# New orders of work on five engines in the mixing stage of a two-layer streaming encoder

## The chip, the cores and the metric

The kernel runs on one core of a Trainium2 chip. The metric is the device time of one execution in microseconds (us). The kernel before took 1371.34 us in the median of 3 runs (1369.79 to 1372.0).

## The reference

Two layers of a hybrid encoder on 320 rows (256 of a prompt, 64 of a sample with caches), 1024 wide, in float32:

```python
for l in range(DEPTH):
    x = x + 0.5 * swiglu(rmsnorm(x, norm_ffn1[l]), w_ffn1_gate[l], w_ffn1_up[l], w_ffn1_down[l])
    m, st = token_mix(rmsnorm(x, norm_mix[l]), w_in[l], ..., w_out[l], ...)
    x = x + m
    x = x + 0.5 * swiglu(rmsnorm(x, norm_ffn2[l]), w_ffn2_gate[l], w_ffn2_up[l], w_ffn2_down[l])
```

`token_mix` multiplies with `w_in` (3848 columns), and splits the columns among three groups of heads: a gated delta rule (short causal convolution, keys and queries scaled to unit norm, a unit lower triangular system solved for each chunk), attention in a band with a bias by relative position, and retention with rotary positions. Their outputs are joined and go through `w_out`. The outputs are the rows and the new states of each group.

## The kernel before, in words

Weights come from HBM in units of 1 MB at most. Each unit is split into two float32r parts whose sum is the weight: ACT makes `whi`, DVE makes `wlo` as the rest. PE then multiplies three times (`hh,whi`, `hl,whi`, `hh,wlo`) into one bank, 128 rows by 320 columns at a time. In the FFN stages PE does nothing else.

In the mixing stage the 16 units of `w_in` (numbered 0 to 15, unit 2 a narrow tail) and two of the four of `w_out` are cut into quarters (step `part:u:q`, 12 matmuls; for `w_out` steps `proj`, 6 matmuls), and between the quarters PE does the small work of the three groups of heads. Four lists of steps, `PE_WORK`, `ACT_WORK`, `DVE_WORK` and `POOL_WORK`, hold the order of each engine, written out by hand; each layer runs through the same lists. An engine takes its steps strictly in this order, and waits on semaphores for what a step needs. So a step that isn't ready holds up all behind it.

The steps that this document speaks of, for the row tiles t = 0, 1 (128 rows of the prompt) and 2 (the 64 rows of the sample):

- `hi:u:c`, `lo:u:c` (lines 1207 and 1613): ACT's and DVE's half c of the split of unit u. PE's first quarter needs half 0, its third quarter half 1.
- `out:u` (L1775, L1777, L1794): DVE moves the result of unit u out of its bank, once PE has done the unit's last quarter.
- `btok:t` on PE turns keys and values of tile t (L848), `btv:t` on ACT copies them out (L1489, L1490), and `oB:0` on PE multiplies with them (L1105, L1108). `pT`, `pTv` (L848, L1510) do the same with the probabilities.
- `G:t` on PE (L843) multiplies keys with keys, `kd:t` on DVE (L1845) takes their diagonal, `kn` on ACT (L1418 to L1420) takes the norms from it with `Ln` and `Exp`, `lm:t` on ACT (L1414) the decay masks with `Exp`, and `U:t`, `W:t` on DVE (L1853, L1857 to L1859) the start of the triangular solve.
- `Y:t:s` and `Z:t:s` on PE (L995, L1017) are its products, level s = 2, 4, 8, ... by level, each in 32x32 pieces; `y:t:s`, `z:t:s` on DVE (L1863; L1872, L1873) take them out. A `Z` needs the `y` before it, a `Y` the `z`.
- `sA`, `sB` on PE (L1073, L1075; L1082, L1084) are attention scores of two heads, `sAv`, `sBv` on DVE (L1921, L1923; L1931) take them out, `mx` (L1937) takes the maxima. `conv` on DVE (L1800) and `tap` on ACT (L1378) are the convolution, `silu` on ACT (L1382) its activation. `qq`, `kt`, `QK` and the rest follow the same pattern.

All small work of PE goes through four banks in turn: the n-th small step of the list uses bank n mod 4, and waits until the step four places ahead of it in the list has been taken out. A new order thus also says anew which step waits for which copy.

ACT holds one table of functions at a time. `Silu` needs another than `Ln` and `Exp`. Where a listed step needs the common table of `Ln` and `Exp` and the last step used `Silu`, the kernel puts a load of that table ahead of the step and of its waits:

```python
if kind in ("silu", "zs", "gs"):
    table = "silu"
elif kind in ("rstd", "gx", "ed", "eD", "lm", "rno", "ex", "crn") and table != LN_EXP:
    act.preload_act_table_set(LN_EXP)
    table = LN_EXP
```

Of the kernel before, what the change touches and what calls it, by code (L numbers as in the profile page):

```python
# [93 lines left out]
PE_WORK = work("""
part:0:0 bkc part:0:1 stat part:0:2 part:0:3 part:1:0 part:1:1 part:1:2 part:1:3 tail sA:0 part:3:0 part:3:1 ba
part:3:2 sB:0 part:3:3 sA:1 part:4:0 part:4:1 sB:1 part:4:2 part:4:3 part:5:0 dcol part:5:1 part:5:2 D:1 part:5:3 D:0
part:6:0 part:6:1 part:6:2 part:6:3 btok:0 part:7:0 pT:0 part:7:1 D:2 pT:1 part:7:2 G:2 part:7:3 part:8:0 G:1 btok:1
G:0 part:8:1 part:8:2 part:8:3 part:9:0 part:9:1 btok:2 part:9:2 oB:0 part:9:3 Y:2:2 Y:0:2 Z:0:2 Y:1:2 sB:2 Z:2:2 sB:3
part:10:0 sA:2 sA:3 Y:2:4 part:10:1 Z:1:2 Y:0:4 kt:0 part:10:2 Y:1:4 Z:0:4 part:10:3 Z:2:4 part:11:0 part:11:1 pT:2
Y:0:8 Z:1:4 pT:3 part:11:2 part:11:3 Y:2:8 QK:2 Y:1:8 Z:0:8 oB:1 Y:0:16 QK:0 Z:1:8 QK:1 Z:2:8 Z:0:16 part:12:0  # L100
part:12:1 Y:1:16 part:12:2 part:12:3 part:13:0 Z:1:16 Y:2:16 Y:0:32 part:13:1 Y:1:32 part:13:2 Z:0:32 Z:2:16 Z:1:32
part:13:3 part:14:0 cqk:0 cqx:0 Y:2:32 ctok:0 Y:0:64 part:14:1 Y:1:64 R:0 oC:0 cqk:1 cqx:1 Z:1:64 Z:0:64 vt:0
part:14:2 ctok:1 vt:2 vn:0 part:14:3 Su:0 vt:1 o:0 kS:1 oC:1 R:1 ctok:2 part:15:0 on:0 lc vn:1 part:15:1 part:15:2
part:15:3 cqk:2 cqx:2 kS:2 o:1 oC:2 Z:2:32 proj:0:0 cm:0 on:1 cm:1 proj:1:0 vn:2 cv:0 R:2 cv:1 kt:1 o:2 proj:0:1 kt:2
proj:1:1 on:2 proj:0:2 Su:1 proj:1:2 proj:0:3 proj:1:3 proj:1:4 proj:0:4 proj:0:5 proj:0:6 proj:1:5 proj:1:6 proj:0:7
proj:1:7 Su:2
""")
ACT_WORK = work("""
hi:1:0 rstd hi:1:1 bkv hi:2:0 hi:3:0 hi:3:1 hi:4:0 hi:4:1 gx tap:2 hi:5:0 hi:5:1 hi:6:0 hi:6:1 tap:3 ex:0 ex:1 hi:7:0
hi:7:1 silu:2 silu:3 eD:1 hi:8:0 hi:8:1 tap:0 pTv:0 btv:0 eD:2 pTv:1 hi:9:0 btv:1 hi:9:1 kn lm:1 lm:2 lm:0 hi:10:0  # L110
hi:10:1 btv:2 tap:1 tap:4 oBv:0 silu:0 silu:1 hi:11:0 qq:0 qq:1 ex:2 ed hi:11:1 ex:3 ktv:0 hi:12:0 pTv:2 pTv:3 hi:12:1
hi:13:0 oBv:1 swap:0 hi:13:1 tap:5 swap:1 hi:14:0 hi:14:1 y:0:32 y:1:32 as:1 as:0 z:0:32 z:1:32 as:2 y:2:32 hi:15:0
y:0:64 silu:4 y:1:64 silu:5 oCv:0 vtv:0 hi:15:1 vnv:0 vtv:2 Suv:0 vtv:1 osq:0 oCv:1 hi:16:0 sh:0 qq:2 rno:0 hi:16:1
sh:1 lcv gs vnv:1 hi:17:0 hi:17:1 zs osq:1 oCv:2 z:2:32 rno:1 csq:0 csq:1 vnv:2 crn:0 crn:1 sh:2 osq:2 ktv:1 sh:3
rno:2 sh:4 sh:5 sh:6 hx ktv:2 sh:7
""")
DVE_WORK = work("""
lo:1:0 out:0 lo:1:1 lo:2:0 lo:3:0 out:1 lo:3:1 out:2 lo:4:0 g1 lo:4:1 g2 out:3 sAv:0 sAv:1 conv:2:0 conv:2:1 lo:5:0
sBv:0 lo:5:1 out:4 sBv:1 mx:0 lo:6:0 conv:3:1 ndc lo:6:1 out:5 conv:3:0 pr:0 lmx:0 lo:7:0 lmx:1 out:6 lo:7:1 conv:0:0
lo:8:0 conv:0:1 kd:2 lmx:2 lo:8:1 kd:1 kd:0 lo:9:0 lo:9:1 out:7 U:1 out:8 U:0 U:2 W:1 W:2 W:0 lo:10:0 y:2:2 y:0:2  # L120
conv:1:0 z:0:2 z:2:2 y:1:2 sBv:2 conv:1:1 sBv:3 sAv:2 y:2:4 lo:10:1 sAv:3 mx:1 z:1:2 y:0:4 lo:11:0 out:9 y:1:4 z:0:4
pr:1 lo:11:1 z:2:4 conv:4:0 y:0:8 lo:12:0 out:10 z:1:4 y:2:8 aT:2 y:1:8 z:0:8 lo:12:1 y:0:16 aT:0 z:1:8 aT:1 out:11
z:2:8 rotv:0 lo:13:0 y:1:16 conv:4:1 z:0:16 out:12 lo:13:1 z:1:16 rotv:1 y:2:16 lo:14:0 conv:5:0 conv:5:1 z:2:16 cqv:0
lo:14:1 cqw:0 ctv:0 out:13 Rv:0 cqv:1 z:0:64 qs:1 cqw:1 z:1:64 ctv:1 qd:1 lo:15:0 kSv:1 oq:0 Rv:1 qs:2 ctv:2 lo:15:1
out:14 lo:16:0 lo:16:1 og:0 out:15 cqw:2 cqv:2 qd:2 lo:17:0 kSv:2 oq:1 lo:17:1 cmv:0 cmv:1 og:1 zg:0 cg:0 gg:0 Rv:2
oq:2 cg:1 gg:1 zg:1 og:2 zg:2 lx Suv:1 res:0 Suv:2
""")
# [1928 lines left out]
```

How the kernel before makes its waits and increments, by code:

```python
            def open_bank(pe, key):  # L432
                k, n = use(key)
                if n:
                    pe.wait_ge(drained[k], n)
# [4 lines left out]
            def wait_filled(eng, key):  # L441
                k, n = use(key)
                eng.wait_ge(filled[k], n + 1)
# [1 line left out]
            def wait_drained(eng, key):  # L445
                k, n = use(key)
                eng.wait_ge(drained[k], n + 1)
# [15 lines left out]
            def do(self, ins, name=None):  # L463
                if name is None:
                    self.done += 1
                    ins.then_inc(self.step, 1)
                    self.eng.wait_ge(self.step, self.done)
                    return
                self.counts[name] = self.counts.get(name, 0) + 1
                ins.then_inc(marks[name], 1)
                self.eng.wait_ge(marks[name], self.counts[name])
# [1 line left out]
            def drain(self, ins, key):  # L473
                k, n = USE[key]
                ins.then_inc(drained[k], 1)
                self.eng.wait_ge(drained[k], self.layer * BANK_USES[k] + n + 1)
# [35 lines left out]
            def load(layer, u, src):  # L512
                sp.wait_ge(lo_done, layer * UNITS + u + 1)
                n = src.shape[1] * src.shape[2]
                dst = raw[:, u % RAW, 0:n].rearrange("p (k c) -> p k c", k=src.shape[1])
                sp.dma_start(dst, src).then_inc(landed[u % RAW], 16)
# [4 lines left out]
            def first_unit(src):  # L522
                sp.wait_ge(lo_done, 1)
                for c, there in ((0, first_there), (1, landed[0])):
                    k = slice(c * KD // 2, (c + 1) * KD // 2)
```

## Time and profile before

| | us |
|---|---|
| median of 3 runs | 1371.34 |
| the profiled execution's own time | 1371.87 |
| its span, first to last instruction | 1370.1 |
| what lies around the span | 1.77 |
| PE busy in the span | 1351.1 (99%) |
| DVE busy | 815.0 (59%) |
| ACT busy | 653.7 (48%) |
| mixing stage of layer 0 | about 253 to 442 of the span |
| mixing stage of layer 1 | about 922 to 1111 of the span |

PE counts as busy from a matmul's start to its modelled end, so a bound engine shows 99%, and what it loses is seen in its idle time and in the granted clock of a stretch. Times below are us from the span's start. A row of the timeline merges instructions of one line that follow each other; a float32 matmul of the small steps is two records in it, a turn of a tile one.

### The profile page before, as it was taken

To read this page: it belongs to the slowest core of one execution; us is meant where nothing else is said; L and a number is where in the kernel's file an instruction comes from. 1 tells how busy PE (TensorE), PEld (TensorE's weight loads), DVE (VectorE), ACT (ScalarE), POOL (GpSimd) and SP (SyncE) were. 2 spreads that over 40 slices of the span, in tenths; PEclk is the share of its full clock that TensorE was granted. 3 is DMA by queue.
4 is the path that set the end of the run, shared out by engine and by line. 5 is a ranking of instruction groups with operands and counts; after the bars stand their busy time and mean duration, and the time that the engine had idled before them with its cause. 6 is when DMAs were issued, how large, how long until landed. Compare 5 with 4: busy or idle time off the path is not lost.

```text
span 1370.1 us, 25567 instructions
## 1 busy us (share of the span) xinstructions
PE 1351.1 (99%) x10657; PEld 1314.9 (96%) x10657; DVE 815.0 (59%) x1026; ACT 653.7 (48%) x832; POOL 124.4 (9%) x186
## 2 busy tenths in 40 slices
...
GB/s 201 238 153 153 124 130 149 169 110 93 94 73 142 154 143 146 151 115 150 168 188 180 147 152 119 152 143 158 120 83 95 93 133 154 152 142 135 124 145 77
DMA packets 228028, 190.13 MB, mean 139 GB/s; under 512 B 6109, under 2 KB 225670, under 8 KB 227942
## 3 DMA queue, kind: packets, MB, share of 16 engines
...
q10 hardware_dynamic: 248, 0.27, 0.1%
q14 instruction: 29, 0.24, 0.1%
...
## 4 chain that ended last, share of the span: by engine, by line
PE 93%; DVE 3%; ACT 2%; issue 0%; DMA 0%; POOL 0%; DVEq 0%; SPq 0%; ACTq 0%; POOLq 0%
PE psum L741 23%; PE psum L743 23%; PE psum L742 23%; PE psum L898 5%; PE psum L900 4%; PE psum L899 4%; PE psum L843 2%; PE psum L848 1%; PE psum L923 1%; PE psum L925 1%; PE psum L924 1%; DMA tok<-in_x_sample 0%; ACT lm L1414 0%; DVE Vn L1857 0%; PE psum L1017 0%
## 5 line engine op out<-in xcount | busy, mean ns | idle before, releaser
L1195 ACT ACTIVATE whi<-raw 128x2048 fp32r<-128x2048 f32 (+1 forms) x154 | 260.7, 1693 | 533.3 <-PE psum L743 527.8
L741 PE MATMUL psum<-hh,whi 128*128 128x320 f32 x1408 | 437.2, 311 | 3.5 <-DVE wlo L1596 3.2
L1596 DVE TENSOR_TENSOR wlo<-raw,whi 128x2048 fp32r<-128x2048 f32 (+1 forms) x154 | 310.8, 2018 | 217.8 <-ACT whi L1195 217.7
L742 PE MATMUL psum<-hl,whi 128*128 128x320 f32 x1408 | 436.2, 310 | 0.0
L743 PE MATMUL psum<-hh,wlo 128*128 128x320 f32 x1408 | 436.2, 310 | 0.0
L741 PEld LDWEIGHTS psum<-hh,whi 128*128 128x128 f32 x1408 | 265.4, 188 | 5.4 <-DVE wlo L1596 3.4
L742 PEld LDWEIGHTS psum<-hl,whi 128*128 128x128 f32 x1408 | 265.4, 188 | 0.1
L743 PEld LDWEIGHTS psum<-hh,wlo 128*128 128x128 f32 x1408 | 265.3, 188 | 0.0
L741 PE MATMUL psum<-act_hi,whi 128*128 128x320 f32 x704 | 217.9, 309 | 0.0
L742 PE MATMUL psum<-act_lo,whi 128*128 128x320 f32 x704 | 217.4, 309 | 0.0
L743 PE MATMUL psum<-act_hi,wlo 128*128 128x320 f32 x704 | 217.4, 309 | 0.0
L898 PE MATMUL psum<-hh,whi 128*128 128x320 f32 x480 | 157.2, 327 | 0.0
L899 PE MATMUL psum<-hl,whi 128*128 128x320 f32 x480 | 149.1, 311 | 0.0
L900 PE MATMUL psum<-hh,wlo 128*128 128x320 f32 x480 | 149.0, 310 | 0.0
L742 PEld LDWEIGHTS psum<-act_lo,whi 128*128 128x128 f32 x704 | 132.4, 188 | 0.0
L741 PEld LDWEIGHTS psum<-act_hi,whi 128*128 128x128 f32 x704 | 132.4, 188 | 0.0
L743 PEld LDWEIGHTS psum<-act_hi,wlo 128*128 128x128 f32 x704 | 132.4, 188 | 0.0
L898 PEld LDWEIGHTS psum<-hh,whi 128*128 128x128 f32 x480 | 91.0, 189 | 4.9 <-issue 2.1
L899 PEld LDWEIGHTS psum<-hl,whi 128*128 128x128 f32 x480 | 91.1, 190 | 1.1 <-issue 1.0
L900 PEld LDWEIGHTS psum<-hh,wlo 128*128 128x128 f32 x480 | 90.9, 189 | 0.0
L1667 DVE TENSOR_TENSOR gs<-psum,rstd 128x640 f32<-128x640 f32 x44 | 36.3, 825 | 85.1 <-PE psum L743 78.2
L1207 ACT ACTIVATE whi<-raw 128x1024 fp32r<-128x1024 f32 x64 | 67.8, 1060 | 36.3 <-PE psum L900 24.7
(350 smaller groups left out, 1416.8 us busy)
## 6 DMA issues: line engine op xcount, KB each, us to landing
...
```

The costliest lines, as they stand in the source:

```text
L741: pe.matmul(out, wh, hi[:, k0 + k, :], start=start and k == 0, stop=False)
L742: pe.matmul(out, wh, lo[:, slot[k] if slot else k0 + k, :], start=False, stop=False)
L743: mm = pe.matmul(out, wl, hi[:, k0 + k, :], start=False, stop=stop and k == nk - 1)
L843: mm = pe.matmul(bank[0:L, h * width:(h + 1) * width], lhs(h), rhs(h), start=True, stop=True)
L848: return pe.transpose(out, src, C("ident", n, n))
L898: pe.matmul(out, wh, hh[:, k, :], start=k == 0, stop=False)
L899: pe.matmul(out, wh, hl[:, k, :], start=False, stop=False)
L900: mm = pe.matmul(out, wl, hh[:, k, :], start=False, stop=k == KD - 1)
L1195: ins = A(whi[:, slot_of(u), 0:n], raw[:, u % RAW, 0:n], ACT.Copy)
L1207: ins = A(whi[:, slot_of(u), cols], raw[:, u % RAW, cols], ACT.Copy)
L1596: V.tensor_tensor(wlo[:, s, 0:n], raw[:, u % RAW, 0:n], whi[:, s, 0:n].bitcast(F32), ALU.subtract).then_inc(lo_done, 1)
L1667: me.do(V.tensor_tensor(gs[:, :, :], psum[:, 2 * f:2 * f + 2, 0:T], rows_of(2), ALU.mult), "gate_normed")
```

## The change

All four lists get a new order. The same steps are done, each once, on the same engines. Of the tables one line in PE's list and one in ACT's, as they were and as they are:

```diff
 PE_WORK = work("""
-part:0:0 bkc part:0:1 stat part:0:2 part:0:3 part:1:0 part:1:1 part:1:2 part:1:3 tail sA:0 part:3:0 part:3:1 ba
...
+part:0:0 part:0:1 bkc stat part:0:2 part:0:3 part:1:0 part:1:1 part:1:2 part:1:3 sA:0 tail part:3:0 sB:0 part:3:1 ba
...
 ACT_WORK = work("""
-hi:7:1 silu:2 silu:3 eD:1 hi:8:0 hi:8:1 tap:0 pTv:0 btv:0 eD:2 pTv:1 hi:9:0 btv:1 hi:9:1 kn lm:1 lm:2 lm:0 hi:10:0
...
+ex:1 silu:2 hi:7:1 silu:3 hi:8:0 pTv:0 tap:0 eD:2 btv:0 silu:0 hi:8:1 pTv:1 hi:9:0 hi:9:1 kn lm:1 lm:2 lm:0 hi:10:0
...
-                    elif kind in ("rstd", "gx", "ed", "eD", "lm", "rno", "ex", "crn") and table != LN_EXP:
+                    elif kind in ("rstd", "gx", "ed", "eD", "lm", "kn", "rno", "ex", "crn") and table != LN_EXP:
                         act.preload_act_table_set(LN_EXP)
```

`kn` joins the steps that load the common table ahead of themselves. In the old order `kn` followed `eD:2`, with that table already there; in the new one `silu:0` stands between, and each layer's list makes two table loads more (29 in the program, 25 before). One line less in the file makes every line number of the kernel after smaller by one.

On PE, in each layer, from the last turn of keys and values (`btok:2`) to the second level of the solve. Before (L848 is `btok:2`, L898 opens a quarter, L1105 and L1108 are `oB:0`, L995 are `Y`, L1017 `Z`, L1082 and L1084 `sB:3`):

```order
L848 MATMUL psum<-cst,bk 64x128
L848 MATMUL psum<-cst,bv 64x128
...
L898 MATMUL psum<-hh,whi 128x320
...
L1105 MATMUL psum<-pT,btv 64x128
...
L1108 MATMUL psum<-kt,btv 64x64
L898 MATMUL psum<-hh,whi 128x320
...
L995 MATMUL psum<-Vn,U 32x32 x24
L1017 MATMUL psum<-Vn,tmp 32x32 x16
L995 MATMUL psum<-Vn,U 32x32 x16
L1017 MATMUL psum<-Vn,Ysb 32x32 x8
L1082 MATMUL psum<-ck,bq 64x128 x2
L1084 MATMUL psum<-bk,bq 64x64 x2
```

In the kernel after, the same place on PE:

```order
L847 MATMUL psum<-cst,bk 64x128
L847 MATMUL psum<-cst,bv 64x128
...
L1104 MATMUL psum<-pT,btv 64x128
...
L1107 MATMUL psum<-kt,btv 64x64
L994 MATMUL psum<-Vn,U 32x32 x24
L1016 MATMUL psum<-Vn,tmp 32x32 x16
L897 MATMUL psum<-hh,whi 128x320
...
L994 MATMUL psum<-Vn,U 32x32 x16
L1081 MATMUL psum<-ck,bq 64x128 x2
L1083 MATMUL psum<-bk,bq 64x64 x2
L1016 MATMUL psum<-Vn,Ysb 32x32 x8
```

The quarter `part:9:2` now stands ahead of `btok:2`, and `part:9:3` behind `Z:0:2`: five small steps follow each other where quarters lay between them.

On DVE, the place where it prepares the solve. Before (L1775 and L1777 are `out`, L1853 is `U`, L1857 to L1859 are `W`):

```order
L1853 TENSOR_TENSOR U<-psum,lm 128x512
L1775 TENSOR_TENSOR up<-psum,rstd 128x2x256
L1777 TENSOR_TENSOR up<-psum,rstd 128x2x64
L1853 TENSOR_TENSOR U<-psum,tmp 128x512
L1853 TENSOR_TENSOR U<-psum,lm 64x256
L1857 SCALAR_TENSOR_TENSOR Vn<-U,cst 32x128 x4
L1858 TENSOR_TENSOR Vn<-Vn,cst 128x128
L1859 STREAM_TRANSPOSE Vn<-Vn 128x128
```

In the kernel after:

```order
L1774 TENSOR_TENSOR up<-psum,rstd 128x2x256
L1776 TENSOR_TENSOR up<-psum,rstd 128x2x64
L1852 TENSOR_TENSOR U<-psum,lm 128x512
L1856 SCALAR_TENSOR_TENSOR Vn<-U,cst 32x128 x4
L1857 TENSOR_TENSOR Vn<-Vn,cst 128x128
L1858 STREAM_TRANSPOSE Vn<-Vn 128x128
L1852 TENSOR_TENSOR U<-psum,tmp 128x512
L1852 TENSOR_TENSOR U<-psum,lm 64x256
```

`out:8` has moved ahead of `U:1`, and `W:1` stands right behind `U:1`, ahead of `U:0`.

## Rows read from the trace of the kernel before

**Rows 1.** The page: its span, and the busy time of each engine
```profile
span 1370.1 us, 25567 instructions
...
PE 1351.1 (99%) x10657; PEld 1314.9 (96%) x10657; DVE 815.0 (59%) x1026; ACT 653.7 (48%) x832; POOL 124.4 (9%) x186
```

**Rows 2.** The page: the chain that ended last, by engine
```profile
PE 93%; DVE 3%; ACT 2%; issue 0%; DMA 0%; POOL 0%; DVEq 0%; SPq 0%; ACTq 0%; POOLq 0%
```

**Rows 3.** Windows: stretch, its length, busy us per engine (instructions), granted clock, DMA
```profile
253.00:330.00 77.00, 77.00 (x547) 72.32 (x545) 60.22 (x134) 45.60 (x81) 15.26 (x29) 1.00 0.45 137
330.00:350.00 20.00, 17.11 (x373) 15.23 (x370) 17.30 (x40) 11.24 (x21) 1.35 (x7) 0.91 0.19 55
350.00:442.00 92.00, 91.82 (x1108) 83.39 (x1108) 69.20 (x122) 69.04 (x128) 9.58 (x12) 1.00 0.29 90
999.00:1019.00 20.00, 17.13 (x370) 15.25 (x370) 17.19 (x40) 11.14 (x21) 1.35 (x7) 0.91 0.18 55
```

**Rows 4.** Timeline of PE: start us, us, line, tile, [idle before <- releaser]
```profile
316.37 0.27 PE L848 MATMUL psum<-cst,bk 128*128 128x128 f32 x1
...
322.83 0.31 PE L900 MATMUL psum<-hh,wlo 128*128 128x320 f32 x1
322.98 0.34 PE L898 MATMUL psum<-hh,whi 128*128 128x320 f32 x1
...
326.86 0.27 PE L848 MATMUL psum<-cst,bv 128*64 128x128 f32 x1
...
328.82 0.32 PE L1105 MATMUL psum<-pT,btv 128*64 128x128 f32 x1
...
331.96 0.71 PE L995 MATMUL psum<-Vn,U 32*32 32x32 f32 x48
333.64 0.45 PE L1017 MATMUL psum<-Vn,tmp 32*32 32x32 f32 x32 [0.96 <-DVE tmp L1863]
...
335.99 0.69 PE L1082 MATMUL psum<-ck,bq 64*64 64x128 f32 x4 [1.32 <-DVE Vn L1873]
...
344.01 0.66 PE L848 MATMUL psum<-cst,qkv 128*128 128x128 f32 x4 [0.29 <-DVE prob L1923]
...
346.74 0.35 PE L995 MATMUL psum<-Vn,U 32*32 32x32 f32 x20 [0.31 <-DVE Vn L1873]
```

**Rows 5.** Windows of the stretch right after the idle time of PE
```profile
335.99:336.83 0.84, 0.84 (x8) 0.72 (x9) 0.66 (x3) 0.00 (x0) 0.00 (x0) 0.50 0.00 0
336.83:339.10 2.27, 2.27 (x10) 2.27 (x9) 2.13 (x5) 0.00 (x0) 0.00 (x0) 0.51 0.01 4
```

**Rows 6.** Timeline of DVE, same layer
```profile
323.61 0.69 DVE L1775 TENSOR_TENSOR up<-psum,rstd 128x512 f32<-128x512 f32 x1
...
325.27 0.69 DVE L1853 TENSOR_TENSOR U<-psum,tmp 128x512 f32<-128x512 f32 x1 [0.64 <-ACT tmp L1414]
...
326.44 1.24 DVE L1857 SCALAR_TENSOR_TENSOR Vn<-U,cst 32x128 f32<-32x128 f32 x4
...
331.62 1.23 DVE L1613 TENSOR_TENSOR wlo<-raw,whi 128x1024 fp32r<-128x1024 f32 x1
...
333.20 0.29 DVE L1863 TENSOR_TENSOR tmp<-psum,cst 128x128 f32<-128x128 f32 x1
...
340.84 0.29 DVE L1921 SCALAR_TENSOR_TENSOR prob<-psum,bias 128x128 f32<-128x128 f32 x1 [1.28 <-PE psum L1075]
...
346.95 1.22 DVE L1613 TENSOR_TENSOR wlo<-raw,whi 128x1024 fp32r<-128x1024 f32 x1
```

**Rows 7.** Timeline of ACT, same layer
```profile
310.04 0.22 ACT L1511 ACTIVATE kt<-psum 64x64 f32<-64x64 f32 x1
...
319.38 0.30 ACT L1418 ACTIVATE gt<-gt,cst 128x12 f32<-128x12 f32 x1 [0.42 <-DVE U L1845]
...
327.80 0.38 ACT L1490 ACTIVATE btv<-psum 64x256 f32<-64x256 f32 x1
...
331.06 1.28 ACT L1382 ACT_TABLE_LOAD   x1
```

More of the change, by code:

```diff
@@ L94 @@
 PE_WORK = work("""
-part:0:0 bkc part:0:1 stat part:0:2 part:0:3 part:1:0 part:1:1 part:1:2 part:1:3 tail sA:0 part:3:0 part:3:1 ba
[L96 to L104, printed above, removed]
@@ L105 @@
-proj:1:1 on:2 proj:0:2 Su:1 proj:1:2 proj:0:3 proj:1:3 proj:1:4 proj:0:4 proj:0:5 proj:0:6 proj:1:5 proj:1:6 proj:0:7
-proj:1:7 Su:2
+part:0:0 part:0:1 bkc stat part:0:2 part:0:3 part:1:0 part:1:1 part:1:2 part:1:3 sA:0 tail part:3:0 sB:0 part:3:1 ba
+part:3:2 part:3:3 sA:1 part:4:0 sB:1 part:4:1 part:4:2 part:4:3 part:5:0 dcol part:5:1 part:5:2 D:1 part:5:3 D:0
+part:6:0 part:6:1 btok:0 part:6:2 part:6:3 pT:0 part:7:0 part:7:1 pT:1 D:2 part:7:2 part:7:3 G:2 G:1 part:8:0 btok:1
+G:0 part:8:1 part:8:2 part:8:3 part:9:0 part:9:1 part:9:2 btok:2 oB:0 Y:2:2 Y:0:2 Z:0:2 sB:2 part:9:3 Y:1:2 sB:3 Z:2:2
@@ new lines @@
+part:10:0 sA:2 sA:3 Z:1:2 part:10:1 part:10:2 Y:2:4 part:10:3 Y:0:4 kt:0 Y:1:4 Z:0:4 Z:2:4 part:11:0 part:11:1 Y:0:8
+pT:2 pT:3 part:11:2 Z:1:4 Y:2:8 QK:2 Z:0:8 Y:1:8 part:11:3 oB:1 QK:0 Y:0:16 Z:1:8 QK:1 Z:2:8 Z:0:16 part:12:0 Y:1:16
+part:12:1 part:12:2 Z:1:16 Y:2:16 part:12:3 Y:0:32 part:13:0 part:13:1 Y:1:32 Z:0:32 part:13:2 Z:2:16 Z:1:32 part:13:3
+part:14:0 cqk:0 cqx:0 ctok:0 Y:2:32 part:14:1 Y:0:64 Y:1:64 R:0 oC:0 cqk:1 cqx:1 vt:0 Z:1:64 Z:0:64 part:14:2 vt:2
+ctok:1 vn:0 part:14:3 Su:0 vt:1 o:0 kS:1 oC:1 part:15:0 R:1 ctok:2 vn:1 on:0 part:15:1 lc part:15:2 part:15:3 cqk:2
@@ L107 @@
+cqx:2 kS:2 Z:2:32 o:1 oC:2 proj:0:0 cm:0 on:1 cm:1 vn:2 proj:1:0 cv:0 cv:1 R:2 o:2 kt:1 proj:0:1 proj:1:1 kt:2 on:2
+proj:0:2 Su:1 proj:1:2 proj:0:3 proj:1:3 proj:1:4 proj:0:4 proj:0:5 proj:0:6 proj:1:5 proj:1:6 proj:0:7 Su:2 proj:1:7
 """)
 ACT_WORK = work("""
-hi:1:0 rstd hi:1:1 bkv hi:2:0 hi:3:0 hi:3:1 hi:4:0 hi:4:1 gx tap:2 hi:5:0 hi:5:1 hi:6:0 hi:6:1 tap:3 ex:0 ex:1 hi:7:0
-hi:7:1 silu:2 silu:3 eD:1 hi:8:0 hi:8:1 tap:0 pTv:0 btv:0 eD:2 pTv:1 hi:9:0 btv:1 hi:9:1 kn lm:1 lm:2 lm:0 hi:10:0
-hi:10:1 btv:2 tap:1 tap:4 oBv:0 silu:0 silu:1 hi:11:0 qq:0 qq:1 ex:2 ed hi:11:1 ex:3 ktv:0 hi:12:0 pTv:2 pTv:3 hi:12:1
@@ L112 @@
[L112 to L115, printed above, removed]
+hi:1:0 bkv rstd hi:1:1 hi:2:0 hi:3:0 hi:3:1 hi:4:0 hi:4:1 gx tap:2 hi:5:0 hi:5:1 tap:3 hi:6:0 ex:0 hi:6:1 hi:7:0 eD:1
```

27 lines of the change are left out of this document (16 added, 11 removed).

## The prediction, made blind

> **What bounds the kernel now.** I read the page first: PE is busy 1351.1 of 1370.1 us [rows 1], and the chain that ended last is 93% PE [rows 2]. No reordering removes a matmul, so what the change can give back is what PE loses in the mixing stage, and the question is where. The windows over the stage say it: before 330 and after 350 of the span PE is idle 0.0 and 0.18 us, but in the 20 us between it is busy 17.11, at a mean granted clock of 0.91. Layer 1 shows the same 20 us, 17.13 and 0.91 [rows 3]. So 2.9 us of idle time stand in one place per layer, and a slow clock beside it.
>
> The timeline of PE in that place names them: 0.96 ahead of `Z:0:2`, 1.32 ahead of `sB:3`, 0.29 ahead of `kt:0`, 0.31 ahead of `Y:1:4`, each ended by DVE [rows 4]: 2.88 us. Right behind the second the granted clock is 0.50 (1.2 of 2.4 GHz) for 3.11 us [rows 5]. At full clock the matmuls of a quarter start 0.15 apart (322.83 and 322.98, [rows 4]); ten of them took 2.27 here, so they lost 0.8, and `sB:3` at 0.50 lost up to half of its 0.84: I put the slow stretch at 1.2 to 1.5, and take 1.3. Before it PE had been idle for 0.96 and 1.32 us, with only the small 32x32 products in the 1.4 us between. All that could be won is thus 4.2 us per layer, 8.4 in all, 0.6% of the time: the change acts on a small remainder, whatever else it moves.
>
> **The change, part by part.** The time of the profiled execution is 1371.87 (span 1370.1, 1.77 around it), 0.53 above the median of the runs; I work out differences on it and take them from 1371.34.
>
> *The waits that go.* Where PE stood 0.96 for `Z:0:2` and 1.32 for `sB:3`, the quarter `part:9:3` now stands behind `Z:0:2`: 1.85 us of work that covers the second wait. The waits of 0.29 and 0.31 go too if DVE keeps its pace there: minus 2.88, minus 1.3 if the clock stays up.
>
> *A new wait at `oB:0`.* It needs `btv:2`. So far the quarter `part:9:2` lay between: the last turn of `btok:2` starts at 326.86, `oB:0` at 328.82 [rows 4]. Now `oB:0` follows at once, and PE waits for ACT's two copies (0.38 each, the second at 327.80, [rows 7]), with 0.1 to 0.15 for each handover: 1.05. Bounds: 0.8 (the copies alone), 1.9 (as far apart as `oB:0` stood before). It is 1.05 if ACT is free, and with the masks done by 325.2 (below) and one split half behind them, it is.
>
> *The wait at `Z:0:2` stays.* DVE's order sets it. When PE ends unit 8 (322.83 and 0.31: 323.14, [rows 4]) DVE now does `out:8` first (1.02, from 323.61 to where `U:0` begins to wait, [rows 6]), then `U:1` 0.72 as `U:0` takes, `U:0` and `U:2` (325.27 to 326.44: 1.17), the three `W` (326.44 to 331.62: 5.18), `lo:10:0` and `y:2:2` (331.62 to 333.20: 1.58), `y:0:2` 0.29, and 0.25 for two handovers [rows 6]. That is 10.2 us: `Z:0:2` at 333.35, where it stood at 333.64. DVE loses the 0.64 of idle time ahead of `U:0`, as `W:1` fills it, but gets `out:8` in front. PE meanwhile has three quarters, `btok:2`, the wait of 1.05, `oB:0` and two `Y`, and is done at 331.95: idle for 1.4. Whatever `oB:0` waits is hidden here, and comes back if DVE is faster. Then `part:9:3`, `Y:1:2`, `sB:3`, `Z:2:2`: `part:10:0` at 336.9, where it stood at 336.83. Up to here nothing is won: 2.28 of idle time went, 2.45 came.
>
> *Two new waits for DVE.* `part:10:2` needs `lo:10:1`, which follows `sAv:2` and now `z:2:2`. `sAv:2` waited 1.28 for PE and will again [rows 6]; it comes 0.13 after `sA:3`, at about 339.8, and 0.78, 0.65 and 1.23 later `lo:10:1` is done at 342.5, while PE is there at 341.8 and waits 0.8 with the handover. `part:11:0` needs `lo:11:0`, and `y:2:4` and `out:9` now come ahead of it on DVE: 6.3 after `lo:10:1`, 348.85 by the durations of [rows 6], with PE there at 348.45: 0.4. Bounds for the two together: 0 (if PE is late anyway) and 2.4. What DVE lost ahead of `sAv:2` is what hid these two before.
>
> *The clock.* PE is idle 1.05, works about 1.9 (`oB:0`, two `Y`), and is idle 1.4. That is spread wider than the old 0.96 and 1.32 around 1.4 of small work [rows 4], so I take the slow stretch as gone, with doubt.
>
> *The sum for one layer.* By position: `part:11:0` stood at about 349.8 (346.74 and 3.0 of work behind it), and comes at 349.0: 0.8 earlier, 0.5 by the sum of the terms (2.88 and 1.3 less, 1.05, 1.4, 0.8 and 0.4 more); I take 0.7. From there on PE had 0.18 of idle time in 92 us [rows 3], and the new list has 38 groups of small steps between quarters, not 39, with fewer changes from full products to 32x32 ones. I give that 0.3, bounds minus 0.8 (a late copy somewhere, as the waits of 0.3 in [rows 4]) and plus 0.8. So 1.0 per layer, 2.0 in all.
>
> *The table loads.* Two more per layer, each 1.28 [rows 7], at `silu:0` and ahead of `kn`, and `eD:1` moves ahead of `silu:2`, so that `eD:2` pays a load that `eD:1` paid. I cost them at nothing. Ahead of `kn`: ACT waited 0.42 there for `kd` [rows 7], and the load stands ahead of that wait. `kn` began at 319.38, and the last mask was done where `U:0`'s wait ended, at 325.2 [rows 6, 7]; with `out:8`, `U:1` and `W:1` ahead of it `U:0` now comes at about 326.9, so ACT may be 1.7 later than it was. The one place with little cover is `pTv:1`, whose copy frees the bank of `btok:1`: it ended at 310.26 and PE turned at 316.37, 6.1 later [rows 4, 7]. Two loads (2.56), `silu:0` (0.74) and about 1.0 for a later `tap:0` come ahead of it now: 314.6, against 316.1, so 1.5 is left. That `kn` was added to the list is no gain by itself: the old order never came to `kn` without the table.
>
> Here the Trainium skill speaks against the change ("ScalarE: Activation LUTs", What ACT_TABLE_LOAD costs): it budgets about 2.66 us for each switch, a drain of 1.38 with the load of 1.28, and wants calls batched by table. In this trace the load is 1.28, and it starts 0.02 after the copy ahead of it ended (331.04 and 331.06), so no drain shows. By the page the margin of 1.5 at `pTv:1` would be gone; by the row it holds. That is the last rival below.
>
> **The rivals.**
> - *The slow clock stays, once per layer.* For it: two waits of 1.05 and 1.4 lie as near as the old ones did. Against it: twice the work between. It costs the 1.3 again: 0.3 per layer slower, 1371.9.
> - *DVE isn't late for `lo:10:1` and `lo:11:0`.* For it: DVE was busy 17.30 of 20 us there [rows 3], so 2.7 of idle time might move. Against it: its wait for `sA:3` stays in the order. 1.2 more per layer: 1366.9.
> - *Slower: the clock falls twice per layer,* once behind each new wait, on `part:9:3` and again on `part:10:0`, since the waits now lie apart. For it: one fall behind 2.3 us of idle time in [rows 4, 5]. Against it: nothing in the trace shows a fall behind a single wait of 1.3. It needs both falls to decide: minus 0.3, minus 1.3 again, 3.2 slower in all: 1374.5.
> - *ACT becomes late at `pTv:1`* by 1.4, if a switch costs 2.66 and not 1.28: `btok:1` waits, `kd:0` and the whole chain behind it with it: 2.8 more than forecast, 1372.1. The row on the load is against it.
>
> **How the numbers follow.** The forecast, 1371.34 less 2.0, is 1369.3 (0.42), with its own range of 1367.7 to 1371 from the bounds above. The clock falls once as before 0.24; no waits for DVE 0.17; the clock falls twice 0.10; ACT late 0.07. The range from 1366.2 to 1373.6 reaches into the second and third rival on either side. What can be told from no change is 0.2%, 2.7 us: below 1368.6 or above 1374.1. Faster: nearly all of the second rival, a third of the forecast, a little of the first: 0.34. Slower: most of the third rival, the worst of the others: 0.12. Within: 0.54.
>
> **What would show it right or wrong.** Right: in the profile after, the windows about 328 to 350 of the span still show PE idle 3 to 4 us, at a clock of 1.0; an idle time of about 1 ahead of the first L1104 matmul released by ACT L1489, one of about 1.4 ahead of L1016 released by DVE L1862, and PE or its queue waiting for L1612 ahead of the quarters 10:2 and 11:0. Wrong in part: a granted clock of about 0.5 somewhere in these 20 us (first and third rival), no wait for L1612 (second), or PE idle ahead of the turns at about 316, released by ACT L1510 (fourth). What would make it wrong altogether: idle time of PE outside 315 to 350 in layer 0, above all behind 350, where I counted on none.

## The result and the profile after

The kernel after took 1376.88 us (median of 6, 1375.69 to 1380.08), the kernel before 1371.21 (1369.79 to 1372.0) beside it: ratio 1.0043, 95% interval 1.0031 to 1.0056, so 5.7 us slower (4.3 to 7.7). I had said 1369.3, in a range up to 1373.6.

The page of the profiled execution (1377.0; line numbers are smaller by one than before), its span, its busy engines and its chain, beside [rows 1, 2]:

```profile
span 1375.2 us, 25569 instructions
...
PE 1352.8 (98%) x10657; PEld 1315.0 (96%) x10657; DVE 815.9 (59%) x1026; ACT 659.0 (48%) x836; POOL 128.9 (9%) x186
...
PE 91%; DVE 5%; ACT 1%; issue 1%; DMA 1%; POOL 0%; DVEq 0%; SPq 0%; ACTq 0%; POOLq 0%
```

PE is as busy as before (1.7 us more), the span is 5.1 longer: PE waits more, and the chain passes through DVE for 5% instead of 3%. Where, the windows say (stretch, length, busy us of PE, PEld, DVE, ACT, POOL, granted clock, DMA share, GB/s), beside [rows 3]:

```profile
330.00:350.00 20.00, 17.16 (x388) 14.96 (x388) 17.17 (x40) 13.49 (x28) 0.58 (x3) 1.00 0.18 56
350.00:380.00 30.00, 29.02 (x530) 26.29 (x532) 25.81 (x49) 19.11 (x29) 0.00 (x0) 1.00 0.25 76
380.00:445.00 65.00, 64.12 (x582) 57.44 (x583) 45.09 (x78) 50.48 (x97) 12.52 (x14) 1.00 0.30 99
1001.00:1021.00 20.00, 17.78 (x331) 15.61 (x335) 15.73 (x38) 12.09 (x23) 0.58 (x3) 0.91 0.18 54
```

Two things stand here that I had not forecast. Behind 350 PE is idle for 1.86 us; before it was 0.18. And the slow clock is gone in layer 0 (1.00) but not in layer 1 (0.91). PE's waits in the whole profile, with what ended them (us, times, longest):

```profile
...
PE psum L1016 <- DVE tmp L1862: 2.9, 2, 1.4
PE psum L1104 <- ACT btv L1489: 2.1, 2, 1.0
PE psum L897 <- DVE wlo L1612: 1.5, 4, 0.5
...
PE psum L922 <- POOL o_lo L686: 1.4, 2, 0.7
...
PE psum L899 <- issue: 0.9, 1, 0.9
```

Of the lines shown, the first three are the waits I foretold; the last two are not. Their rows on PE in layer 0, beside [rows 4]:

```profile
330.68 0.29 PE L1104 MATMUL psum<-pT,btv 128*64 128x128 f32 x1 [1.03 <-ACT btv L1489]
...
334.17 0.45 PE L1016 MATMUL psum<-Vn,tmp 32*32 32x32 f32 x32 [1.45 <-DVE tmp L1862]
...
343.47 0.41 PE L897 MATMUL psum<-hh,whi 128*128 128x320 f32 x1 [0.51 <-DVE wlo L1612]
...
350.04 0.38 PE L897 MATMUL psum<-hh,whi 128*128 128x320 f32 x1 [0.25 <-DVE wlo L1612]
...
359.72 0.31 PE L898 MATMUL psum<-hl,whi 128*128 128x320 f32 x1
360.96 0.31 PE L899 MATMUL psum<-hh,wlo 128*128 128x320 f32 x1 [0.93 <-issue]
...
439.38 0.41 PE L922 MATMUL psum<-o_hi,whi 128*128 128x320 f32 x1 [0.69 <-POOL o_lo L686]
```

To find the whole loss I take the start of each quarter from the start of the layer's first quarter `part:0:0` (254.87 and 925.28; before 253.76 and 922.52), and subtract the same distance of before. `part:11:0` starts at 350.04 and 1022.13 (before 349.77 and 1018.61), so it is 0.84 earlier in layer 0 and 0.75 later in layer 1. I call all up to here the head, the rest the tail. The tail adds, in layer 0 and 1:

| stretch | layer 0 | layer 1 | what is seen |
|---|---|---|---|
| 11:0 to 12:0 | 1.03 | 0.16 | 0.93 of it the stall inside `part:11:3`, ended by nothing that the profile names; layer 0 alone |
| 12:0 to 13:3 | 0.52 | 0.53 | the same small steps in five groups, not four |
| 13:3 to 15:3 | 0.33 | 0.33 | `lc` alone between two quarters |
| 15:3 to `proj:0:5` | -0.34 | -0.35 | fewer groups |
| `proj:0:5` to `proj:0:6` | 0.86 | 0.86 | the wait for POOL |
| `proj:0:6` to the next stage | 0.21 | 0.21 | `Su:2` |
| sum | 2.61 | 1.74 | |

The last column says what stands there. That it is the cause is shown by a run for the wait for POOL (sh6), for the stall (shift48) and for the groups from 12:0 on (tailfix), not for the rows of -0.34, 0.33 and 0.21.

With the head that is 1.77 and 2.49, of which 0.1 each comes back right behind the stage; the FFN stages are unchanged to 0.02. The rest of the 5.1 by which the spans differ, 1.1, lies in the start-up and is no effect of the change: newtail, sh6, p113 and ocover (below), which start in the same way, began the first mixing stage 0.7 to 1.1 earlier than before did.

### The profile page after: what moved, and what is told of

Its sections match the earlier page's. It is cut to its first block, busy times and chain, and to the rows that moved or that the text cites. A ratio compares the mean times of both kernels' runs of the same rounds, so it can differ in the third digit from the quotient of the medians.

```text
span 1375.2 us, 25569 instructions
## 1 busy us (share of the span) xinstructions
PE 1352.8 (98%) x10657; PEld 1315.0 (96%) x10657; DVE 815.9 (59%) x1026; ACT 659.0 (48%) x836; POOL 128.9 (9%) x186
## 4 chain that ended last, share of the span: by engine, by line
PE 91%; DVE 5%; ACT 1%; issue 1%; DMA 1%; POOL 0%; DVEq 0%; SPq 0%; ACTq 0%; POOLq 0%
PE psum L740 23%; PE psum L741 23%; PE psum L742 23%; PE psum L897 5%; PE psum L899 4%; PE psum L898 4%; PE psum L842 2%; DVE wlo L1612 1%; PE psum L847 1%; DVE qkv L1799 1%; DMA tok<-in_x_sample 1%; PE psum L1016 0%; PE psum L994 0%; DVE Vn L1856 0%; PE psum L922 0%
## 5 line engine op out<-in xcount | busy, mean ns | idle before, releaser
L898 PE MATMUL psum<-hl,whi 128*128 128x320 f32 x480 | 148.8, 310 | 0.0
L898 PEld LDWEIGHTS psum<-hl,whi 128*128 128x128 f32 x480 | 90.8, 189 | 1.6 <-issue 1.4
L1632 DVE TENSOR_TENSOR prod<-gs,psum 128x640 f32<-128x640 f32 x44 | 36.1, 822 | 82.0 <-PE psum L742 82.0
```

What stands on the lines that cost most here:

```text
L898: pe.matmul(out, wh, hl[:, k, :], start=False, stop=False)
L1632: me.do(V.tensor_tensor(prod[:, :, :], gs[:, :, :], psum[:, 2 - 2 * f:4 - 2 * f, 0:T], ALU.mult), "product")
```

## The experiments

All medians stand beside runs of the kernel before on the same chip. newhead, newhead2, mended, tailfix and best1 to best4 have the line numbers of before, newtail and the others those of after (shift48: larger by two).

**Head and tail apart.** newhead and newtail cut all four lists at one point, where both orders have done the same steps (PE behind `part:11:1`).

```diff
 newhead: new order up to the cut, old order behind it
 newtail: old order up to the cut, new order behind it
 newhead2: as newhead, but on DVE
-lo:11:1 conv:4:0 z:2:4
+lo:11:1 z:2:4 conv:4:0
```

> All four lists in the new order up to the quarter 11:1 (on DVE up to z:2:4, on ACT up to ktv:0, on POOL up to last:5), and in the old order from there on; the load line for kn stays. Theory (the head of the new orders does what was foretold, and the tail behind 350 us is what costs): PE reaches part:11:0 about 0.8 us earlier than before in a layer without a slow clock, and about 0.7 later in a layer where the clock falls behind the wait at Z:0:2; from there on no difference. 1369.6 if the clock falls in neither layer, 1371.2 if in one. The waits for sh:6 and lc are gone. Rival (the new head leaves ACT and DVE late, and the idle time behind 350 is the head's debt): the tail loses its 2 us per layer here too, 1375 or more.

> The counterpart: all four lists in the old order up to the quarter 11:1 and in the new order behind it. Theory (the tail costs): the waits of 0.96, 1.32, 0.29 and 0.31 of the kernel before are there again, and behind 350 us PE loses 1.8 to 2.6 us per layer: 1371.2 and 4.4, 1375.6; 1374.5 if the idle time of 1.1 us inside part:11:3 of layer 0, which nothing in the profile ends, doesn't come again. The wait of 0.85 ahead of proj:0:6 for POOL's sl:6 is there in both layers. Rival (the head's debt): 1371.2, as before.

newtail: 1374.47, ratio 1.0027 (1.0017 to 1.0036). In its profile the tail costs 2.95 and 1.79, more than the 3.4 by which the medians differ: in layer 0 of this profile the clock stayed at 1.00 and the old head gained 1.27, as the table below has it. PE's waits show both unforeseen ones again:

```profile
PE psum L922 <- POOL o_lo L686: 1.4, 2, 0.7
PE psum L899 <- issue: 1.2, 1, 1.2
```

newhead: 1377.98, ratio 1.0048 (1.0035 to 1.0061), a miss for my theory: 6.9 slower. In its profile (an execution of 1380.95) PE stood at `pT:3`, and DVE shows why (PE, then DVE):

```profile
358.75 0.81 PE L848 MATMUL psum<-cst,prob 128*128 128x128 f32 x5 [1.56 <-DVE Vn L1873]
```
```profile
356.31 1.74 DVE L1800 SCALAR_TENSOR_TENSOR qkv<-up,par_all,qkv 128x323 f32<-128x323 f32 x3
358.08 0.28 DVE L1872 TENSOR_TENSOR Vn<-Vn,psum 64x128 f32<-64x128 f32 x1
```

`pT:3` needs the bank that `z:2:4` frees, and at my seam `conv:4:0` stood ahead of it on DVE, as the new tail wants it and the old one does not. Behind this single wait of 1.56 the clock fell too: from 360.41 on it was at 0.50 for 3.41 us, and in layer 1 likewise. Between 11:0 and 12:0 newhead lost 3.11 and 2.88, up to 11:0 1.69 and 0.67, and from the quarter 12:0 on it stays flat to 0.02 in both layers. So most of the loss was the seam's. newhead2 mends it.

> newhead with its seam mended: on DVE z:2:4 again ahead of conv:4:0, as the old tail has it. In newhead PE stood 1.6 us per layer at pT:3, whose bank z:2:4 frees, behind conv:4:0. Theory A (the head is worth nothing by itself: at the same number of slow stretches it is 0.4 to 0.7 us per layer slower than the old one, and the clock falls in it once more often over the two layers; from the quarter 12:0 on nothing is lost): 1371.1, plus 1.1, plus 1.3: 1373.5, and 1372.2 in an execution with no more slow stretches than before. In the profile the quarter 12:0 comes 0.4 later than before where the clock falls in neither, about 0.7 with one slow stretch, 1.65 with two. Theory B (as predicted: the new head gains 0.7 per layer): 1369.7. Theory C (the head's debt comes back behind 350 in other places): over 1375.

newhead2: 1372.25, ratio 1.0012 (1.0003 to 1.0021). The quarter 12:0 comes 0.64 and 0.71 late, and the next stage 0.64 and 0.73: as theory A has it for one slow stretch in each layer: both stretches of 20 us ran at 0.91, as in before, and 1372.2 was its time for that case. So the new head by itself makes the kernel 1.3 slower, and the new tail 3.4: together 4.7, within the interval of the result.

**The head and the clock.** The profiles of all kernels that have the new head and are otherwise the same up to 11:0 (14 layers, with those below), against the granted clock of the 20 us that begin 76.24 behind `part:0:0`, as [rows 3] has them for before:

| granted clock of the 20 us | old head: shift of 11:0 | new head | new head, `btok:2` moved |
|---|---|---|---|
| 1.00 | -1.27 (1 layer) | -0.84, -0.85 (2) | -0.68 to -0.84 (4) |
| 0.91 | 0, 0, 0.06 (3) | 0.60 to 0.80 (7) | none |
| 0.83 | none | 1.63 to 1.77 (5) | none |

At the same clock the new head is 0.4 to 0.8 slower than the old one (at 1.00 by a single layer of the old), and each layer draws its clock anew: the same order, with the same waits of 1.03 and 1.45, has 1.00, 0.91 or 0.83. A layer at 0.83 has not two slow stretches but one, twice as long. It is 6.83 us at 0.50 in the five layers where it begins within the second wait, as in newhead, and 3.41 in the seven where it begins 0.3 to 1.4 behind it, as in newhead2:

```profile
333.10:339.93 6.83, 6.13 (x101) 5.52 (x101) 4.85 (x12) 2.04 (x3) 0.19 (x1) 0.50 0.01 4
```
```profile
333.55:336.96 3.41, 3.41 (x50) 2.90 (x51) 2.65 (x6) 0.51 (x1) 0.19 (x1) 0.50 0.02 7
```

ocover parts the two waits by a quarter.

```diff
 ocover, against after; mended, against newhead2 (PE)
-part:9:1 part:9:2 btok:2 oB:0
+part:9:1 btok:2 part:9:2 oB:0
```

> The kernel after with one move in PE's list: btok:2 ahead of part:9:2 again, so that the quarter lies between btok:2 and oB:0 as in the kernel before. Theory (DVE sets when Z:0:2 can start, and the wait of 1.05 at oB:0 is hidden behind that): the wait at oB:0 goes, but btok:2 now waits 1 to 1.4 for the bank that U:0 frees, or Z:0:2 waits 2.4; in either case Z:0:2 starts where it did, and the quarters from 10:0 on stand where they stood, apart from the clock: 1376.9. Rival (the wait at oB:0 costs what it shows): 1 us less per layer, 1374.8.

> newhead2 (new head, old tail) with btok:2 ahead of part:9:2 again, as in ocover. Theory (the forecast head is right but for its clock: with the idle time of PE parted by a full quarter the clock stays up in both layers, and then the head is 0.8 per layer faster than the kernel before with its one slow stretch per layer): 1369.4, mean clock 0.997, and in the profile the quarter 12:0 stands 0.8 earlier than before in both layers. Rival (the clock has nothing to do with where the idle time lies; ocover was faster by chance): as newhead2, 1372.2.

ocover: 1374.52, ratio 1.0026 (1.0014 to 1.0038), 2.4 less than after. The time is the rival's (1374.8), but the waits are near the theory's, 1.50 at `btok:2` and 1.02 at `Z:0:2`, and 11:0 stands where it stood at full clock. So the gain is the clock's, which I had left out of the number: the mean granted clock of its six executions is 0.996 to 0.998, against 0.992 to 0.996 in after. mended does the same without the new tail: 1369.56, ratio 0.9993 (0.9984 to 1.0002), clock 0.996 to 0.998 in eleven executions. Its waits and its windows:

```profile
327.71 0.30 PE L848 MATMUL psum<-cst,bk 128*64 128x128 f32 x1 [1.50 <-DVE U L1853]
...
332.93 0.45 PE L1017 MATMUL psum<-Vn,tmp 32*32 32x32 f32 x32 [1.01 <-DVE tmp L1863]
```
```profile
329.86:349.86 20.00, 18.20 (x397) 15.88 (x396) 17.17 (x40) 13.47 (x26) 0.57 (x3) 1.00 0.19 56
997.73:1017.73 20.00, 18.25 (x398) 15.90 (x397) 17.14 (x40) 13.48 (x26) 0.58 (x3) 1.00 0.19 55
```

There is 2.5 us of idle time here, as in after, but a whole quarter, `btok:2`'s turns and `oB:0` lie between the two waits, not the 2.0 us of `oB:0` and small products. The clock stays at 1.00 in both layers, and 11:0 comes 0.84 and 0.68 earlier: the 0.7 that I had foretold. It is 1.4 faster than before, the most of all kernels here, but the interval reaches to no change.

**The pieces of the tail.**

```diff
 sh6, against after (ACT)
-sh:5 hx sh:6
+sh:5 sh:6 hx
 p113, against after (PE)
-part:11:2 Z:1:4 Y:2:8 QK:2 Z:0:8 Y:1:8 part:11:3
+part:11:2 part:11:3 Z:1:4 Y:2:8 QK:2 Z:0:8 Y:1:8
 tailfix: sh6, and on PE
-on:0 part:15:1 lc part:15:2
+on:0 lc part:15:1 part:15:2
-part:12:0 Y:1:16 part:12:1 part:12:2 Z:1:16 Y:2:16 part:12:3 Y:0:32 part:13:0 part:13:1 Y:1:32 Z:0:32 part:13:2
+part:12:0 part:12:1 Y:1:16 part:12:2 part:12:3 part:13:0 Z:1:16 Y:2:16 Y:0:32 part:13:1 Y:1:32 part:13:2 Z:0:32
```

> The kernel after with one swap in ACT's list: sh:6 ahead of hx, as in the kernel before. Theory: the idle time of 0.85 us ahead of proj:0:6 goes in both layers and nothing else moves: 1.7 less than the kernel after, 1375.2. Rival (PE is then late for the next step, hx's own unit or sh:7, so that the wait only moves): the same time as the kernel after, 1376.9.

sh6: 1375.53, ratio 1.0042 (1.0029 to 1.0055). The wait for POOL is gone in both layers, and `proj:0:6` follows `proj:0:5` at once. What it was, ACT and POOL of the kernel after show:

```profile
435.22 1.92 ACT L1367 ACTIVATE whi_third<-raw 128x2048 fp32r<-128x2048 f32 x1
437.17 0.47 ACT L1550 ACTIVATE o_hi<-tmp 128x320 fp32r<-128x320 f32 x1
```
```profile
437.78 1.54 POOL L686 TENSOR_TENSOR o_lo<-tmp,o_hi 128x320 fp32r<-128x320 f32 x1 [1.23 <-ACT o_hi L1550]
```

`hx` is 1.92 of ACT's work; behind it `sh:6` comes at 437.17, POOL makes `o_lo` of it from 437.78 to 439.32, and PE starts at 439.38. The median is 1.4 below that of after, not 1.7, but the intervals of the two ratios (1.0042 and 1.0043) lie on each other: the gain stands in the profile, not in the times. Its profile has clocks of 0.91 and 0.83 in the two heads, which can hide it.

> The kernel after with one move in PE's list: part:11:3 right behind part:11:2, as in the kernel before, ahead of Z:1:4, Y:2:8, QK:2, Z:0:8 and Y:1:8. Theory (PE ran out of instructions inside part:11:3, since the many small matmuls ahead of it use up what was fetched; a block of 16 KB of them was fetched from 358.5 to 359.6 and PE stood from 359.7 to 360.7): with two quarters together the fetch has 1.8 us more, and the stall of 1.1 in layer 0 goes: 1375.8; in layer 1 no change. Rival (the stall is a matter of chance, not of order): it comes or not whatever the order, and the time stays within 0.5 of the kernel after; in newtail, which has the same order there as the kernel after, it may then be missing.

p113: 1383.6, ratio 1.0104 (1.0089 to 1.0119). The stall is gone, and the 12 matmuls of `part:11:3` take 1.76 in both layers, but the kernel is 6.7 slower than after. `oB:1` now waits 2.3 for the bank that `y:2:8` frees, behind `lo:12:0` on DVE (PE, DVE):

```profile
362.82 0.32 PE L1104 MATMUL psum<-pT,btv 128*64 128x128 f32 x1 [2.30 <-DVE Ysb L1862]
```
```profile
361.23 1.22 DVE L1612 TENSOR_TENSOR wlo<-raw,whi 128x1024 fp32r<-128x1024 f32 x1
362.49 0.28 DVE L1862 TENSOR_TENSOR Ysb<-psum,cst 64x128 f32<-64x128 f32 x1
```

The quarter that I took away was the cover of DVE's work, and behind the wait the clock stood at 0.50 for 3.41 us in each layer. So p113 doesn't settle what the stall is; shift48 goes for that alone.

```diff
 shift48, against after (PE, at the start)
+for _ in range(48):
+    pe.matmul(psum[:, 0, 0:8], pT0[:, 0:P], pT0[:, 0:8], start=True, stop=True)
 pe.wait_ge(ident_loaded, 16)
```

> The kernel after with 48 more tiny matmuls at the very start, while PE waits for its first rows anyway. Nothing else is moved; only where each later instruction of PE lies among the 16 KB blocks in which they are fetched is another. Theory (the stall of 0.9 to 1.2 in part:11:3 of layer 0, 1.4 behind the end of a fetch in all three profiles that have it, is PE waiting for the next block): the stall leaves this place: gone or with another instruction, in layer 0 or 1; if it is gone, 1 us less, 1375.9. Rival (something in the order there makes it): it stands at the same third matmul of part:11:3 in layer 0 again, and not in layer 1: 1376.9.

In shift48, `part:11:3` of layer 0, with no idle time inside, and the step behind it:

```profile
376.88 0.31 PE L900 MATMUL psum<-hl,whi 128*128 128x320 f32 x1
377.03 0.31 PE L901 MATMUL psum<-hh,wlo 128*128 128x320 f32 x1
...
378.99 0.32 PE L1106 MATMUL psum<-pT,btv 128*64 128x128 f32 x1 [0.34 <-DVE Ysb L1864]
```

The order is that of after, and the stall is gone, in one profile. All six profiles with this order and without the 48 instructions have it (after, sh6, newtail, ocover, noknline, tailfix: 0.9 to 1.2 us, each in layer 0 alone), so it isn't chance, and the order around it is not enough to make it. That what counts is where an instruction lies in the stream is the likeliest reading; the 48 also moved everything later by 17 us. That it is a fetch is inferred: in the six profiles PE went on 1.31 to 1.48 behind the end of a 16 KB instruction packet (in after 1.37 behind 359.59). The gain isn't whole, as a wait of 0.34 for DVE stood behind the stall, as in layer 1. The time of shift48, 1393.53 (ratio 1.0175), can't be compared: I had thought the 48 matmuls hidden behind PE's wait for its first rows, but they took 16.7 us, and the first mixing stage began 17 us later than in after:

```profile
7.54 16.69 PE L854 MATMUL psum<-pT 128*128 128x8 f32 x96
```

> The kernel after with three pieces of its tail put back, all others as they are: on ACT sh:6 ahead of hx; on PE lc again between on:0 and the next quarter, not alone between two quarters; and the seven small steps from Y:1:16 to Z:1:32 in the four groups of the kernel before instead of five, in the same order among themselves. Theory (each extra change from full quarters to small products costs PE 0.35 to 0.5 us, wherever nothing else waits): against sh6 0.35 and 0.5 per layer, 1.7 in all: 1373.8. In the profile the shift against before stays flat from 12:0 to 13:3 and from 15:1 to 15:3. Rival (the changes are hidden behind copies that PE waits for anyway): as sh6, 1375.5.

tailfix: 1382.83, ratio 1.0088 (1.0073 to 1.0102), a miss: 6 slower than after, not 3 faster. The profiled execution took 1389.58, 6.8 more than the median. `Y:0:32` back in its old group saved what it should (from 12:0 to 13:1 the shift is flat, in after it grew by 0.47), so these groups cost 0.47. But `Y:1:32` then came ahead of the copy that it needs (PE, DVE):

```profile
384.55 0.64 PE L992 MATMUL psum<-Vn,U 32*32 32x32 f32 x16 [2.94 <-DVE Vn L1873]
```
```profile
382.51 1.22 DVE L1613 TENSOR_TENSOR wlo<-raw,whi 128x1024 fp32r<-128x1024 f32 x1
383.77 0.29 DVE L1872 TENSOR_TENSOR Vn<-Vn,psum 128x128 f32<-128x128 f32 x1
```

Behind the wait the clock was at 0.50 for 10.24 us from 384.14 on. And with `lc` joined the stretch from 14:3 to 15:3 lost 0.99, not the 0.28 of after, with a wait of 0.50 for a copy of DVE ahead of `lc`. So PE's list can't take these old groups while DVE keeps the new order. What the lone `lc` costs (0.33 in the table) stays unproven.

**The table load ahead of `kn`.**

```diff
 noknline, against after: ("rstd", "gx", "ed", "eD", "lm", "rno", "ex", "crn") without "kn"
```

> The kernel after without the other part of the change: kn doesn't load the common table ahead of itself. The orders are the same; ACT then loads a table for kn's Ln and another for its Exp, both behind kn's wait, and the common one again ahead of the masks: three loads of 1.28 instead of one. Theory (the line is needed by the new order, and is worth what DVE's chain behind the masks loses): the masks come 3.5 later, U:0 of DVE 2.0 later, Z:0:2 by as much: 2 us per layer, 1381. Rival (ACT's slack covers it, as I cost the loads at nothing): 1376.9.

noknline: 1382.46, ratio 1.0093 (1.0077 to 1.0108), 5.6 slower than after. ACT in layer 0:

```profile
318.42 1.28 ACT L1417 ACT_TABLE_LOAD   x1 [1.06 <-DVE U L1844]
319.71 0.31 ACT L1417 ACTIVATE gt<-gt,cst 128x12 f32<-128x12 f32 x1
320.04 1.28 ACT L1418 ACT_TABLE_LOAD   x1
321.33 0.21 ACT L1418 ACTIVATE gt<-gt 128x12 f32<-128x12 f32 x1
...
321.81 1.28 ACT L1358 ACT_TABLE_LOAD   x1
```

Three loads of 1.28 stand there, the first now behind `kn`'s wait. So without the line the new order of `silu:0` costs three loads where after has one. The price is more than the 4 us that I named: `btok:2`, which needs the bank of `U:0`, waited 2.0, and the heads ran at 0.74 and 0.83.

**Can the stretch be shortened at all?** DVE's list alone, in before (best1, best2; best3 also on ACT) and in mended (best4):

```diff
 best1
-U:1 out:8 U:0 U:2 W:1 W:2 W:0 lo:10:0 y:2:2 y:0:2 conv:1:0 z:0:2 z:2:2 y:1:2 sBv:2 conv:1:1
+U:1 W:1 out:8 U:0 U:2 W:2 W:0 lo:10:0 y:2:2 y:0:2 z:0:2 z:2:2 y:1:2 sBv:2 conv:1:0 conv:1:1
 best2: conv:1:0 as in best1, U and W as in before, and
-sAv:2 y:2:4 lo:10:1 sAv:3 mx:1
+sAv:2 sAv:3 y:2:4 lo:10:1 mx:1
 best3: best2, and z:1:2 ahead of mx:1; on ACT lm:0 ahead of lm:2
 best4: mended, with U:1 ahead of out:8, lo:10:0 behind y:0:2, lo:10:1 ahead of z:2:2
```

> The kernel before, all of it, with DVE's list alone changed in one place: W:1 right behind U:1 and ahead of out:8, and conv:1:0 behind sBv:2, no longer between y:0:2 and z:0:2. Theory (DVE's order, not PE's, sets the waits at 332 to 336): W:1 fills the 0.64 that DVE waits ahead of U:0, so that Z:0:2 waits 0.3, not 0.96; without the 1.74 of conv:1:0 ahead of z:0:2 the wait of 1.32 at sB:3 shrinks to 0.2; conv:1:0 goes into the 1.28 that DVE waits ahead of sAv:2. 1.5 us per layer less, and with 0.5 instead of 2.3 us of idle time there the clock should fall less often, 0 to 1.3 more per layer: 1368.1 down to 1365.5. Rival (the time comes back at kt:0, Y:1:4 and lo:10:1, since DVE has the same work to do up to there): 1371.

> The kernel before with DVE's list alone changed: conv:1:0 behind sBv:2 instead of between y:0:2 and z:0:2, and sAv:3 ahead of y:2:4 and lo:10:1. The order of U and W stays, since in best1 btok:2 waited 1.1 for the bank of U:0, and kt:0 waited 1.9 for sAv:3. Theory (DVE is late only at these two places, and has 1.28 of idle time ahead of sAv:2 to take conv:1:0): the wait at sB:3 shrinks from 1.32 to 0.1, kt:0 doesn't wait, the quarter 12:0 comes 1.0 to 1.2 earlier in each layer at the same number of slow stretches, and the clock may stay up after less idle time: 1369 down to 1366.5. Rival (up to Y:1:4 DVE is the bound, so what PE wins is lost again at the waits for z:1:2 and lo:11:0): 1371, as best1 without its wait at btok:2.

> best2 with two more moves: on ACT lm:0 ahead of lm:2, and on DVE z:1:2 ahead of mx:1. Theory (DVE is the bound from 318 to 347, so only its own idle time and what stands ahead of PE's needs can be won): U:0 no longer waits 0.64 for lm:0, so that Z:0:2 waits 0.3 instead of 0.96; Y:1:4 no longer waits 0.7 for z:1:2. Against best2 1.0 to 1.3 less per layer: 1367.5, between 1366.5 and 1369 by the clock. Rival (what is won at Z:0:2 comes back at lo:10:1 and lo:11:0, since DVE's work up to there is the same but for 0.64): 0.6 less per layer, 1368.7.

> mended with three moves in DVE's list and nothing else: U:1 ahead of out:8, which waits 0.29 for PE; lo:10:0 (1.23) behind y:2:2 and y:0:2, which Z:0:2 waits for; lo:10:1, for which PE waits 0.67 ahead of part:10:2, ahead of z:2:2. Theory (DVE's chain bounds the stretch): 0.3 and 0.5 less at btok:2 and Z:0:2, 0.6 less at part:10:2, so 1.0 to 1.4 per layer if the clock stays up: 1366.8 to 1367.6. Rival (as in best1 to best3, what is won at one wait is lost at the next, here at lo:11:0 and kt:0): 1369.0 to 1369.6.

Measured 1372.91, 1369.85, 1370.34 and 1369.94; ratios 1.0018 (1.0008 to 1.0027), 0.9995 (0.9986 to 1.0004), 0.9999 (0.9990 to 1.0008), 0.9995 (0.9986 to 1.0004). The rivals had the mechanism each time: what is won at one wait is lost at the next. They didn't have every number: best1 is 2.0 slower than before, beyond its interval, as PE waited 1.1 at `btok:2` and 1.9 at `kt:0`; best2 came between theory and rival, and best3 1.6 above its rival's time. best3's waits in layer 0:

```profile
333.62 0.42 PE L1017 MATMUL psum<-Vn,tmp 32*32 32x32 f32 x29 [0.60 <-DVE tmp L1863]
...
341.76 0.66 PE L848 MATMUL psum<-cst,qkv 128*128 128x128 f32 x4 [0.33 <-DVE prob L1923]
...
343.34 0.41 PE L898 MATMUL psum<-hh,whi 128*128 128x320 f32 x1 [0.92 <-DVE wlo L1613]
```

`part:10:0` came 1.8 earlier than before there, and by 12:0 only 0.4 to 0.5 was left. In these four 12:0 came at most 1.05 earlier (best4, at a clock of 1.00), and the old order itself, in the one layer that drew 1.00 (newtail), had 11:0 1.27 earlier. I read this as DVE's work being the bound from about 318 to 349; another order isn't excluded. No kernel here beats before beyond its interval. best4, with the order of mended on PE, had a mean clock of 0.994 in three of its eleven executions, so the quarter between the waits may not keep the clock up with every order of DVE; its profile, at 0.997, doesn't show where it fell.

## Why the prediction was wrong, point by point

- *The new waits*: right to 0.3. `oB:0` 1.03 (forecast 1.05), `Z:0:2` 1.45 (1.4), `lo:10:1` 0.51 (0.8), `lo:11:0` 0.25 (0.4). `part:11:0` came 0.84 earlier (0.7) in layer 0.
- *The old waits* at `sB:3`, `kt:0` and `Y:1:4`: gone, as said. That the wait at `oB:0` is hidden behind DVE held too: ocover takes it away, and nothing behind it moves.
- *The clock, "taken as gone, with doubt"*: failed. It was gone in 2 of 14 layers with this head. I argued from how far the idle times lay apart, which was the right question with the wrong answer: with a quarter between them (ocover and mended, four of four profiled layers) the clock stayed, with 2.0 us of `oB:0` and small products it did not. The first rival, one slow stretch per layer, had it. The third, a fall behind each new wait, did not: no slow stretch began before the second wait, and the clock of 0.83 in 5 layers is one longer stretch. The short one cost 1.4 to 1.6, the long one 1.0 more. Over the 14 layers the head stands 0.8 late, not 0.7 early.
- *The rest of the stage behind 350, "0.3 gained, bounds minus 0.8 to plus 0.8"*: the step that failed most. It lost 2.61 and 1.74. I credited it with the groups of the whole list, and counted these one short: 39 now, 40 before. But up to `part:11:1` there are 19 instead of 22, where PE waits for DVE anyway, and behind it 20 instead of 18, where nothing hides them. And I looked there for late copies of DVE, not at what `hx` does to `sh:6` on ACT and POOL; those rows were in the order of before, and [rows 3] shows why this stretch deserved it: with 0.18 of idle time in 92 us there was next to nothing to win from waits, and only fewer groups (perhaps the 0.34 behind 15:3) could give anything.
- *The table loads cost nothing*: right. ACT in layer 0 of after:

```profile
316.98 2.15 ACT L1206 ACTIVATE whi<-raw 128x1024 fp32r<-128x1024 f32 x2
319.15 1.28 ACT L1358 ACT_TABLE_LOAD   x1
320.44 0.30 ACT L1417 ACTIVATE gt<-gt,cst 128x12 f32<-128x12 f32 x1
```

The split halves ahead of the load ended at 319.13, 0.02 earlier, and PE shows no wait at `btok:1`, so the fourth rival fell. (Its 1.4 was a slip of my sum: two switches at 1.38 more each, less the margin of 1.5, are 1.3.) The Trainium skill ("ScalarE: Activation LUTs", What ACT_TABLE_LOAD costs) budgets a drain besides the load; this trace shows none here either.
- *"What would make it wrong altogether: idle time behind 350"*: that is what happened.

The sum of what was measured: the tail 2.61 and 1.74, the head 0.8 in each layer on average over the 14, 5.95, against 5.7 by the medians. In the profiled execution alone the head came out even (-0.84 and 0.75), since one of its two layers drew the full clock.
